# Token squares on a diagonal, and a few instructions put elsewhere in the squared-ReLU MLP

## The edit

In the entry block ScalarE squares each token tile as it arrives, rows being tokens, with the sum of a row as an accumulated output (tok_squares, one column a tile). The next block's VectorE multiplies the identity by these columns, which puts each token's sum on a diagonal; the matrix of ones then adds it over the partitions as it did the total. The 8 squares and 8 additions of the old norm are gone. VectorE's copies into h stand ahead of the page-table arithmetic. Five gain vectors are loaded later, by SP in the next block. In down, the second halves of T4 (exact) and T2 (low) of the first group go from step 3 to step 4. At the end of up, ScalarE rounds B21 ahead of its wait for P5, and copies E3 ahead of the first four weight pieces.

```diff
@@ -139,6 +139,7 @@
 ...
     k.page_rows = sb("page_rows", [P, 2, DEC], I32)
+    k.tok_squares = sb("tok_squares", [P, 16])
     k.n_dve = 0
@@ -337,12 +338,10 @@
 ...
             "x_first", "x_last", "consts", "ident_in", "filled"))
+        squared = passing_sem(k, "x_squared")
         pairs = [(t, min(t + 2, FULL)) for t in range(1, FULL, 2)]
         middle = [passing_sem(k, f"x_middle{j}") for j in range(len(pairs))]
-        small = [(k.g_kv, dr["norm_kv"].rearrange("(t p) -> p t", p=P)),
-                 (k.g_q, dr["q_norm"][0].rearrange("(t p) -> p t", p=P))]
-        small += [(k.g_mix[:, j, :], dr["norm_mix"][j].rearrange("(t p) -> p t", p=P)) for j in range(2)]
-        small += [(k.g_mlp[:, j, :], dr["norm_mlp"][j].rearrange("(t p) -> p t", p=P)) for j in range(2)]
+        x_squares = mem.enter_context(nc.sbuf_tensor("x_squares", [P, D], F32))
         with nc.Block() as block:
@@ -353,7 +352,7 @@
 ...
                 sp.dma_start(x_in[TAIL:LAST, FULL, :], dr["x_sample"][:, 0, :]).then_inc(last, 16)
-                sp.wait_ge(filled, 3)
+                sp.wait_ge(filled, 4)
                 for j, w in enumerate((dr["hg_wq"][0], dr["hg_wf"][0])):
@@ -363,21 +362,32 @@
 ...
                                   allow_slow_non_contiguous=True).then_inc(table_in, 16)
-                for dst, src in small:
-                    act.dma_start(dst[:, :] if dst.shape != src.shape else dst, src,
-                                  allow_slow_non_contiguous=True).then_inc(consts, 16)
-                act.wait_ge(filled, 3)
-                nc.scalar.activation(k.rstd[:, 0:1], k.eps[:, 0:1], ACT.Square).then_inc(consts, 16)
-                act.wait_ge(consts, 16 * len(small) + 16)
+                act.dma_start(k.g_mix[:, 0, :], dr["norm_mix"][0].rearrange("(t p) -> p t", p=P),
+                              allow_slow_non_contiguous=True).then_inc(consts, 16)
+                act.wait_ge(filled, 4)
+                for t in range(NT):
+                    n = P if t < FULL else LAST
+                    if t == 0:
+                        act.wait_ge(first, 32)
+                    if t % 2 == 1 and t < FULL:
+                        act.wait_ge(middle[t // 2], 16)
+                    if t == FULL:
+                        act.wait_ge(last, 32)
+                    nc.scalar.activation(x_squares[0:n, :], x_in[0:n, t, :], ACT.Square,
+                                         accum_out=k.tok_squares[0:n, t:t + 1]).then_inc(squared, 1)
+                    act.wait_ge(squared, t + 1)
+                act.wait_ge(consts, 16)
+                act.sem_inc(k.sq_ready, KD)
 ...
                 nc.gpsimd.memset(k.eps[:, :], EPS).then_inc(filled, 1)
+                nc.gpsimd.memset(k.tok_squares[:, :], 0.0).then_inc(filled, 1)
                 nc.gpsimd.memset(k.w_raw[:, :, :], 0.0).then_inc(filled, 1)
                 nc.gpsimd.memset(k.h[:, :, NTOK:T], 0.0).then_inc(filled, 1)
-                pool.wait_ge(filled, 3)
+                pool.wait_ge(filled, 4)
                 split_block(k, pool, 0, WB)
@@ -408,6 +418,13 @@
 ...
                         nc.vector.memset(quarter[j * PAGES:(j + 1) * PAGES, c, :], 2 * j + c).then_inc(numbered, 1)
+                for t in range(NT):
+                    n = P if t < FULL else LAST
+                    dve.wait_ge(k.g_done, t + 1)
+                    nc.vector.tensor_copy(
+                        k.h[:, :, t * P:t * P + n],
+                        k.G[:, t % 2, 0:2, :].rearrange("p b (f n) -> p (b f) n", n=P)[:, :, 0:n]
+                    ).then_inc(k.g_free, 1)
                 dve.wait_ge(numbered, 2 * (P // PAGES))
@@ -415,13 +432,6 @@
 ...
                                             ALU.add).then_inc(numbered, 1)
-                for t in range(NT):
-                    n = P if t < FULL else LAST
-                    dve.wait_ge(k.g_done, t + 1)
-                    nc.vector.tensor_copy(
-                        k.h[:, :, t * P:t * P + n],
-                        k.G[:, t % 2, 0:2, :].rearrange("p b (f n) -> p (b f) n", n=P)[:, :, 0:n]
-                    ).then_inc(k.g_free, 1)
                 dve.wait_ge(numbered, 2 * (P // PAGES) + 3)
@@ -515,7 +525,7 @@
 ...
         g_head = sb("g_head", [P, KD])
-        total, root, sq = K, Q, qf
+        total, root = K, Q
         root_rows = k_one[0:NB * SIDE, :, :].rearrange("p b n -> p (b n)")[:, 0:TC]
@@ -535,6 +545,9 @@
 ...
         consts = sem("consts")
+        gains = [(k.g_kv[:, :], dr["norm_kv"]), (k.g_q[:, :], dr["q_norm"][0]), (k.g_mix[:, 1, :], dr["norm_mix"][1])]
+        gains += [(k.g_mlp[:, j, :], dr["norm_mlp"][j]) for j in range(2)]
+        all_consts = (SIDES + 2 + len(gains)) * 16
         lin = sem("lin")
@@ -577,6 +590,9 @@
 ...
                     load_block(k, sp, w0 + slot, slot % 2, KD, P, rows_of(w, KD, 0, P))
+                for dst, src in gains:
+                    sp.dma_start(dst, src.rearrange("(t p) -> p t", p=P),
+                                 allow_slow_non_contiguous=True).then_inc(consts, 16)
                 head(1)
@@ -616,6 +632,7 @@
 ...
                     (split_block if n else cast_block)(k, pool, w0 + 4 * HEADS + n, width)
+                pool.wait_ge(consts, all_consts)
                 m.pool(pool)
@@ -824,8 +841,8 @@
 ...
                 for t in range(KD):
-                    norm_act_tile(k, act, t, lambda t: k.h[:, t, :], lambda t: k.g_mix[:, 0, t:t + 1],
-                                  lambda t: sq[:, t % 2, :], x_hi, sq0)
+                    nc.scalar.activation(x_hi[:, t, :], k.h[:, t, :], ACT.Copy,
+                                         scale=k.g_mix[:, 0, t:t + 1]).then_inc(k.hi_ready, 1)
                 for j in range(SIDES):
@@ -975,19 +992,29 @@
 ...
                 act.wait_ge(s_stored, 32 * HEADS + 32)
+                act.wait_ge(consts, all_consts)
                 m.act(act, lambda t: act.wait_ge(k.g_free, FINAL_ADD[t] + g_out0))
 ...
                 link = Chain(dve, k.dve_chain, k.n_dve)
+                whole = total[:, 0:FULL * P].rearrange("p (t n) -> p t n", n=P)
+                nc.vector.tensor_tensor(whole, k.ident[:, :].unsqueeze(1).broadcast_to([P, FULL, P]),
+                                        k.tok_squares[:, 0:FULL].unsqueeze(2).broadcast_to([P, FULL, P]),
+                                        ALU.mult).then_inc(k.sq_added, KD - 1)
+                nc.vector.tensor_tensor(total[:, FULL * P:T], k.ident[:, 0:T - FULL * P],
+                                        k.tok_squares[:, FULL:NT].broadcast_to([P, T - FULL * P]),
+                                        ALU.mult).then_inc(k.sq_added, 1)
+                for t in range(KD):
+                    dve.wait_ge(k.hi_ready, x0 + t + 1)
+                    nc.vector.scalar_tensor_tensor(out=x_lo[:, t, :], in0=k.h[:, t, :], scalar=k.g_mix[:, 0, t:t + 1],
+                                                   in1=x_hi[:, t, :], op0=ALU.mult,
+                                                   op1=ALU.subtract).then_inc(k.x_ready, 1)
                 nc.vector.memset(o_head[:, NTOK:T], 0.0).then_inc(zeroed, 1)
 ...
                     nc.vector.tensor_copy(ident_side[at, :], k.ident[at, at]).then_inc(zeroed, 1)
-                for t in range(KD):
-                    norm_dve_tile(k, dve, t, lambda t: k.h[:, t, :], lambda t: k.g_mix[:, 0, t:t + 1],
-                                  lambda t: sq[:, t % 2, :], x_hi, x_lo, total[:, :], sq0, x0)
                 nc.vector.memset(pick[:, :, :], 0.0).then_inc(zeroed, 1)
@@ -996,7 +1023,7 @@
 ...
-                dve.wait_ge(consts, (SIDES + 2) * 16)
+                dve.wait_ge(consts, all_consts)
                 raw, e, share, rest, floor = (lb[:, :, j] for j in range(5))
@@ -1402,7 +1429,7 @@
 ...
-FIRST_DVE = (("low", "B11", 0, 1), ("exact", "T4", 2, 3), ("low", "T2", 2, 3), ("low", "T3", 5, 6), ("low", "T4", 7, 8),
+FIRST_DVE = (("low", "B11", 0, 1), ("exact", "T4", 2, 4), ("low", "T2", 2, 4), ("low", "T3", 5, 6), ("low", "T4", 7, 8),
              ("exact", "T1", 9, 11), ("low", "T1", 12, 13), ("low", "B22", 16, 17))
@@ -1918,13 +1945,13 @@
 ...
         self.load_operand(act, "T2", 0)
+        for half in range(2):
+            high_operand("B21", 0, half)
         act.wait_ge(self.up_done, self.at("up_done", PRODUCT["P5", last]))
         self.load_operand(act, "T1", 0)
-        for half in range(2):
-            high_operand("B21", 0, half)
+        early("E3", "P7", last)
         for n in range(D_LEAD):
             high_piece(n)
-        early("E3", "P7", last)
         square("C22", last)
 ...
         square("C12", last)
```

## The computation

```python
def rmsnorm(x, g):
    xf = x.astype(jnp.float32)
    y = xf * lax.rsqrt(jnp.mean(xf * xf, axis=-1, keepdims=True) + EPS)
    return (y * g.astype(jnp.float32)).astype(x.dtype)

def sq_relu_mlp(x, w_up, w_down):
    h = jax.nn.relu(x @ w_up)
    return (h * h) @ w_down

for layer in range(DEPTH):
    xn = rmsnorm(h, p["norm_mix"][layer])
    ...
    h = h + mix.astype(h.dtype)
    h = h + sq_relu_mlp(rmsnorm(h, p["norm_mlp"][layer]), p["w_up"][layer], p["w_down"][layer])
```

## Baseline

| | before |
|---|---|
| time, median of 3 (lowest to highest) | 2812.95 us (2807.03 to 2815.95) |
| the profiled execution's time / span | 2805.93 us / 2804.1 us |
| granted TensorE clock, mean | 0.986 |
| busy PE / DVE / ACT / POOL | 96% / 61% / 35% / 33% |

### One profiled run, no edit

The page is one execution under the profiler, slowest core; times in us unless marked ns, Lnnn a source line. Parts: engine busy times, 40 slices in busy tenths (PEclk is TensorE's granted clock), DMA queues, the critical chain, the costliest instruction groups (busy, mean ns, idle before and its releaser), DMA issues. The chain is left out here.

```text
span 2804.1 us, 56349 instructions
## 1 busy us (share of the span) xinstructions
PE 2683.0 (96%) x23298; PEld 2538.2 (91%) x23298; DVE 1722.4 (61%) x2427; ACT 971.1 (35%) x1622; POOL 911.9 (33%) x629
## 2 busy tenths in 40 slices
PE   6999999989899999999998999899999999999998
PEld 6989999879899999999997899767698999999998
DVE  6566666654943438888756666445449343488885
ACT  3122222221543344333413444333225334343333
POOL 2100000012344336656531101011134434366663
PEclk9999999999999999999999999999999999999999
DMA  4111111122233349666311001177322332586663
GB/s 109 45 53 54 55 55 56 54 87 62 89 119 103 110 142 301 184 212 202 96 32 46 26 29 41 51 288 281 123 98 78 106 109 96 182 287 196 192 198 114
DMA packets 369405, 333.75 MB, mean 119 GB/s; under 512 B 29360, under 2 KB 305632, under 8 KB 367104
## 3 DMA queue, kind: packets, MB, share of 16 engines
q1 hardware_dynamic: 331824, 269.33, 30.3%
q0 software_dynamic: 4608, 41.95, 3.9%
q10 hardware_dynamic: 32720, 18.76, 2.4%
HBM read 270.41 MB, written 59.57 MB: 118 GB/s over the span
## 5 line engine op out<-in xcount | busy, mean ns | idle before, releaser
L1747 POOL TENSOR_TENSOR d_lo<-d_raw,d_hi 128x512 fp32r<-128x512 f32 x224 | 408.4, 1844 | 273.3 <-ACT d_hi L1812 141.0
L1975 PE MATMUL G<-T_lo,wS_hi 128*128 128x262 f32 x768 | 219.7, 286 | 5.8 <-DVE T_lo L2112 5.8
L1739 POOL TENSOR_TENSOR wA_lo<-wA_raw,wA_hi 128x512 fp32r<-128x512 f32 x92 | 122.9, 1338 | 312.0 <-DVE wS_raw L2127 284.4
L1975 PE MATMUL G<-T_lo,d_hi 128*128 128x262 f32 x768 | 218.4, 284 | 0.0
L1975 PE MATMUL G<-T_hi,wS_lo 128*128 128x262 f32 x768 | 218.4, 284 | 0.0
L1975 PE MATMUL G<-T_hi,wS_hi 128*128 128x262 f32 x768 | 218.2, 284 | 0.0
L1975 PE MATMUL G<-T_hi,d_lo 128*128 128x262 f32 x768 | 218.2, 284 | 0.0
L1975 PE MATMUL G<-T_hi,d_hi 128*128 128x262 f32 x768 | 218.0, 284 | 0.0
L1812 ACT ACTIVATE d_hi<-d_raw 128x512 fp32r<-128x512 f32 x224 | 131.4, 621 | 208.7 <-DVE d_raw L2301 194.8
L233 PE MATMUL G<-h_x_lo,w_hi 128*128 128x350 f32 x768 | 178.5, 341 | 13.1 <-DVE h_x_lo L295 9.3
L1739 POOL TENSOR_TENSOR wS_lo<-wS_raw,wS_hi 128x512 fp32r<-128x512 f32 x128 | 168.3, 1337 | 56.9 <-ACT wS_hi L1780 56.9
(11 more groups left out here) (476 smaller groups left out, 8241.3 us busy)
## 6 DMA issues: line engine op xcount, KB each, us to landing
d_raw<-in_w_down SPq DMA_DIRECT2D x192, 256.0 KB, 3.5
kept_a<-ring SPq DMA_DIRECT2D x128, 262.0 KB, 2.8
T_raw<-kept_a SPq DMA_DIRECT2D x26, 1048.0 KB, 7.8
B_raw<-kept_a SPq DMA_DIRECT2D x24, 1048.0 KB, 6.2
wA_raw<-in_w_up SPq DMA_DIRECT2D x96, 256.0 KB, 3.3
d_spare<-in_w_down SPq DMA_DIRECT2D x64, 256.0 KB, 3.6
T_second<-kept_a SPq DMA_DIRECT2D x8, 1048.0 KB, 7.3
wS_raw<-in_w_up SPq DMA_DIRECT2D x32, 256.0 KB, 3.8
```

What stands on the lines that cost most here:

```text
L1739: nc.gpsimd.tensor_tensor(self.low_of(x, p)[:, :, :], self.w_raw[p % 2][x][:, :, :], self.w_hi[p % 2][x][:, :, :], ALU.subtract).then_inc( ...
L1747: nc.gpsimd.tensor_tensor(self.d_lo[n % D_SLOTS][:, :, :], self.d_raw[n % D_SLOTS][:, :, :], self.d_hi[n % D_SLOTS][:, :, :], ALU.subtract ...
L1975: last = nc.tensor.matmul(self.bank(slot, c), w[u][:, j, :], moving[v][:, j, c * QUARTER:(c + 1) * QUARTER], start=(first and j == 0 and ( ...
```

## Timing with the edit

Run time went down by 0.61%.

| | before | after |
|---|---|---|
| time, median of 5 (lowest) | 2812.95 us (2807.03) | 2796.2 us (2790.96) |
| ratio, 95% interval | | 0.9939 [0.9925, 0.9952] |
| the profiled execution's time / span | 2805.93 / 2804.1 us | 2796.2 / 2794.4 us |
| granted TensorE clock, mean | 0.986 | 0.986 |

The kernel is faster by 16.8 us in the medians and by 17.2 us by the ratio. One of the five executions after took 14133.94 us; it stands in the median of 2796.2 us, is left out of the ratio, and without it the median after is 2794.2 us.

A forecast was written before the change was run, and what follows sets the result against it. TensorE was taken as busy 96% of the span, so only its standstills count. Entry 11.4 us, end of up 3.0 us and down 2.0 us sum to 16.4 us, 0.6%: 2797 us, range 2791 to 2804.

The forecast's parts named there:

- the entry: Entry: copies before the page table save 5.9 us, a shorter second block 3.4 us, later tiles 2.1 us; together 11.4 us.
- E3's early copy: End of up: TensorE's 2.2 us wait for E3 falls to 0.6 us after P7, about 1.5 us per MLP.
- the two halves: Down: TensorE's 1.0 us wait for a VectorE addition behind second halves goes when they follow it; 2.0 us in two MLPs.
- the waits between the feature tiles: Entry, later tiles: VectorE's additions held them for 2.1 us, which go too.
- 3.0 in all: End of up: about 1.5 us per MLP from copying E3 earlier, 3.0 us in all.
- The strongest way to slower: Five gain loads hold SP's queue before head 1's weights; TensorE stands still some 20 us, time near 2822 us; slower 0.03.

## Looking back

### Why the time came out as predicted, and the reasons did not

**The outcome.** 2797 us was predicted and 2796.2 us measured, but the sum (11.4 us from the entry, 3.0 us from E3's early copy, 2.0 us from the two halves put a step later) has one term about right, one that no run bears out and one three times too small. That the total fits is luck. The measured gain of 16.8 us comes mainly from two causes. One is the entry: in the trace it brings 10.6 us (the second weight product starts at 43.40 us in place of 54.01 us), timed alone 8.1 us. The other is the two VectorE halves of down's first group: 6.6 us with that one line changed alone (2804.6 against 2811.23 us). A kernel with these two and without E3's early copy is 15.0 us faster (2796.82 against 2811.77 us). What E3's early copy adds to that can't be told from zero.

**The entry: right.** The prediction had the block end at 22.1 us with GpSimd's low part; it ended at 22.9 us, since VectorE's page arithmetic, put last and beside GpSimd, ran until 22.4 us. From there to the first product 2.9 us were predicted and 3.55 us measured: the 26 columns of the second diagonal took 1.02 us (24.07 us), again beside GpSimd. Of the waits between the feature tiles, 2.1 us, 0.3 us were left. 10.6 us came in the trace for 11.4 us predicted; put alone, the copies' order brought 4.8 us of it (the second product at 49.24 us), and the squares on the diagonal with the rest of the entry the other 5.8 us. Timed, the entry alone gave a ratio of 0.9974 [0.9962, 0.9987], that is 7.3 us, with 3.7 to 10.7 us in the interval, which just holds the trace's figure.

**The two halves: mechanism right, size wrong by a factor of three.** In down TensorE waits for an addition of VectorE's that stands behind the second halves of two operands, T4 and T2; the sum took this wait at 1.0 us per MLP, as the one profile of before showed it, and the step that failed is taking that profile as typical. Three other profiles with the halves ahead of the addition show the wait at 2.05 and 3.58 us (the entry alone), 2.21 and 3.44 us (the copies' order alone), and 4.01 and 4.74 us (the change with only the halves put back). Two things lengthen it. T2's second half takes 2.3 in place of 1.24 us when GpSimd is already subtracting as it begins. And VectorE's work before the addition starts when the raw operand T1 lands, so a TensorE at full clock behind the E3 wait only comes to the addition sooner: of the waits with E3 copied late, those of 3.44 and 3.58 us are the two with full clock there, and those of 1.0 to 2.21 us had half clock. The wait is not the whole cost either: behind every one of the six in those three profiles the granted clock was 0.50 to 0.58 for 4 us, 1.7 to 2.0 us more each. With the addition ahead of the halves the same lateness shows as a wait of 0.6 to 2.1 us in the middle of the next product, and the clock stays at 1.00.

**E3's early copy: the wait went, a gain is not shown.** E3 is the copy by ScalarE that frees two PSUM banks for the product P4 at the end of up. TensorE's wait for it fell from 2.2 to 0.7 us as predicted, and the half clock behind it (a mean of 0.59 for 4 us in both MLPs before) went as well. Yet with the entry the time was 2803.65 us without and 2804.87 us with the early copy, and in the complete change 2796.82 us without and 2796.2 us with it (2.2 us by the ratios, 0.9947 and 0.9939, whose intervals overlap). The step that failed is "3.0 in all": it took TensorE's time at P4 for time at the end. VectorE's next work waits for the raw operand T1, whose transfer starts with the end of the product P5 and not with E3, so with P4 earlier VectorE stands late against it: its idle time before that work in the second MLP is 3.5 to 3.9 us with the early copy and 0 to 1.7 us without, and TensorE then waits for low parts of B and T2. That T1's landing is the cause is read from these traces; no run moved the landing. In the traces of the complete change the waits from E3 into down sum to 8.2 us with the early copy and 8.1 us without.

**Account.** TensorE runs the same matmuls in the same order in all eight profiled kernels, so one stretch can be timed in each: the 448 and 530 matmuls that the profile of before has from 1040 to 1100 us and from 2430 to 2500 us, around the end of up and the start of down. They take 130.0 us there, 130.0 us with the halves moved alone, 130.2 us in the complete change, and 130.6 us in it without E3's early copy. With the halves ahead of the addition they take 136.0 us (the entry alone), 136.8 us (the copies' order alone) and 139.3 us (the change with the halves put back). So the old order costs 5 to 9 us here in three profiles, and the profile of before is the exception; its 2805.93 us is the lowest of 14 executions with a median of 2811.23 us. That is why the two profiled spans differ by only 9.7 us, less than the entry's 10.6. That a usual execution before looks like these three is inferred, as there is no second profile of that kernel. The times agree (6.6 us), and so does the granted clock, whose mean over the executions is 0.985 before and 0.987 with the halves moved alone, an estimated 5 us less lost to half clock. Whole spans of single profiles don't show it (2795.6 us with the entry alone, 2796.4 us with the halves moved as well), since half clock falls in other stretches too, and not in the same ones each time. The strongest way to slower, the gain loads on SP's queue, didn't happen: SP issued them by 33.8 us and the next weights at 47.0 us.

**Left open.** Why T1's operand takes 10.4 to 11.4 us to land. Holding back three later weight loads until it was there left VectorE waiting 3.94 us, and the time at 2792.14 us (ratio 0.9938, against 0.9939 for the change as it was). And whether E3's early copy brings up to some 3 us: more executions of the change with and without it would tell.

### What to carry to other kernels

A wait that one profile shows as 1.0 us was 2.05 to 3.58 us in profiles of sibling kernels with the same code there; such profiles are samples of it, and one should look at them before pricing it. When an engine's in-order queue holds both a result that another engine waits for and work that waits itself, putting the result first can be worth more than its visible wait: here 6.6 us for 2.0 us seen, since the wait was often longer and half clock followed it. Removing a wait on the bottleneck gains only if what feeds the next steps is not tied to another event: look at what their transfers are released by.

### What the runs showed of the hardware

The granted clock fell to half (means of 0.57 to 0.64 over 4 us) behind six of nine E3 waits of 2.18 to 2.24 us and behind the one of 2.89 us, and behind every wait of 2.05 us or more for the addition (0.50 to 0.58), but behind none of the waits of 0.6 to 2.12 us in the middle of down with the new order. VectorE and GpSimd slowed each other: a subtraction of 128x1048 took 1.24 us alone and 2.31 to 2.34 us when GpSimd was at work as it began, and GpSimd's rounding of a weight block, 1.04 us alone, took 2.08 us at 22.96 us in the kernel after. Beside that rounding VectorE's multiplication of 26 columns took 1.02 us; it was not measured alone. A load of 1048 KB, T1's operand, took 10.4 to 11.4 us from issue to landing in all sixteen MLPs profiled.
